# Rounding the memory's weights on ScalarE, and first tile pairs stored in order of use

## The edit

In `mem_k` and `mem_v`, from the second round on, ScalarE writes the high part of each unit and GpSimd only the low part. ScalarE's queue takes these copies in among its other work: its copies of keys and values, and in the third and fourth round the join's `x_hi`. The weights for the phases that begin with `tile_pair` are laid out anew for their first round: first half of tile a, first half of tile b, second half of a, second half of b. `tile_pair` then uses the units in the order 0, 1, 2, 3 and gives each one free after its last product, where it used 0, 2, 1, 3 and gave the last three free at the end. VectorE's waits for the first tile follow this.

```diff
-            nc.gpsimd.tensor_scalar(hi, raw, 1.0, 0.0, ALU.mult, ALU.add).then_inc(S("units_hi"), 1)
+            if not scalar_rounds(ph, r):
+                nc.gpsimd.tensor_scalar(hi, raw, 1.0, 0.0, ALU.mult, ALU.add).then_inc(S("units_hi"), 1)
+        def scalar_rounds(ph, r):
+            return ph.name in ("mem_k", "mem_v") and not first(r)
+        def act_unit_hi(act, ph, r, j):
+            n, at = ph.units[j], sum(ph.units[:j])
+            if j == 0:
+                act.wait_ge(*due(f"raw{r % 2}", r // 2 * 16 + (8 * ph.base + 16 * (r % 2))))
+            act.wait_ge(units_used, ph.used(r - 1, j))
+            act.wait_ge(*due("units_hi", 4 * (ph.base + r) + j))
+            nc.scalar.activation(WH[:, SLOT[j]:SLOT[j] + n, :], RAW[:, r % 2, at:at + n, :], ACT.Copy).then_inc(S("units_hi"), 1)
+        def pair_tile(ph, r, i):
+            return ph.used(r, 2 + i if first(r) else 2 * i + 1)
@@ tile_pair
-                    j, t = 2 * i + k // 4, k % 4
+                    j, t = 2 * (k // 4) + i, k % 4
...
-                    if j == 0 and t == 3:
+                    if t == 3:
                         last.then_inc(units_used, 1)
-            last.then_inc(units_used, 3)
@@ dve_b_in, dve_ffn_up, and in the same way the queries of dve_mem_kv
-                dve.wait_ge(units_used, ph.used(r, 1))
+                dve.wait_ge(units_used, pair_tile(ph, r, 0))
@@ act_mem_keys
             for k in range(4):
+                for j in (2 * (k % 2), 2 * (k % 2) + 1):
+                    act_unit_hi(act, PMK, 1 + k // 2, j)
                 act_mem_key(act, k)
             def before(k):
...
+                if k < 2:
+                    for j in (2 * k, 2 * k + 1):
+                        act_unit_hi(act, PMK, 3, j)
                 if k < 4:
                     act_mem_key(act, 4 + k)
@@ act_mem_kv
+            for j in range(7):
+                act_unit_hi(act, PMV, 1 + j // 4, j % 4)
             values(0)
-            act_join(act, "mx", "s4", "mem_pre", lambda k: values(1) if k == 4 else None)
+            act_unit_hi(act, PMV, 2, 3)
+            def before(k):
+                if k < 4:
+                    act_unit_hi(act, PMV, 3, k)
+                elif k == 4:
+                    values(1)
+            act_join(act, "mx", "s4", "mem_pre", before)
@@ layout of b_in, ffn1_up, ffn2_up and mem_q: _paired in place of _tiles
+def _paired(w, order):
+    t = _tiles(w, order)
+    k = w.shape[0] // P
+    halves = t[0].reshape(P, 2, 2, k // 2, P).transpose(0, 2, 1, 3, 4).reshape(1, P, -1)
+    return np.concatenate([halves, t[1:]])
```

More of the change, by code:

```diff
@@ L827, in body @@
                     dve.wait_ge(*due("s1_rb", 1))
-                dve.wait_ge(units_used, PB.used(r, 1))
+                dve.wait_ge(units_used, pair_tile(PB, r, 0))
                 nc.vector.tensor_tensor(B_XB[:, parity, XB0:XB0 + SEQ], PS[2 * parity], RB[:, :], ALU.mult).then_inc(S("b_xb"), 1)
@@ L2037, in queries @@
                 for i in range(2):
-                    dve.wait_ge(units_used, PMQ.used(r, 2 * i + 1))
+                    dve.wait_ge(units_used, pair_tile(PMQ, r, i))
                     nc.vector.scalar_tensor_tensor(out=MQ[:, r * 2 + i, :], in0=PS[2 * parity + i], scalar=MHD ** -0.5, in1=RB[:, :], op0=ALU.mult, op1=ALU.mult).then_inc(S("mq"), 1)
@@ L2299, in layout @@
     w = i["b_w_in"][0]
-    a["b_in"] = _tiles(w, [(m, KB + m) for m in range(KB)])
+    a["b_in"] = _paired(w, [(m, KB + m) for m in range(KB)])
     a["b_gates"] = np.stack([i["b_gate_a_w"][0], i["b_gate_x_w"][0]], 1).transpose(2, 0, 1, 3).reshape(P, -1)
@@ L2304, in layout @@
         both = np.concatenate([i[f"{f}_w_gate_2"][0], i[f"{f}_w_up_2"][0]], 1)
-        a[f"{f}_up"] = _tiles(both, [(m, KF + m) for m in range(KF)])
+        a[f"{f}_up"] = _paired(both, [(m, KF + m) for m in range(KF)])
         a[f"{f}_down"] = _singles(i[f"{f}_w_down_2"][0])
@@ L2322, in layout @@
     a["mem_k"], a["mem_v"] = _tiles(kv[:, :D], pairs), _moving(kv[:, D:])
-    a["mem_q"], a["mem_o"] = _tiles(i["mem_w_q_2"][0], pairs), _tiles(i["mem_w_o_2"][0], pairs)
+    a["mem_q"], a["mem_o"] = _paired(i["mem_w_q_2"][0], pairs), _tiles(i["mem_w_o_2"][0], pairs)
     a["mem"] = i["mem_2"][0].T.reshape(KD, P, MEM).transpose(1, 0, 2)
```

## The program it belongs to

```python
def second_block(x, mem, ...):
    h = x
    f = swiglu(rms_norm_2(h, ffn1_pre_norm), ffn1_w_gate, ffn1_w_up, ffn1_w_down)
    h = h + 0.5 * rms_norm_2(f, ffn1_post_norm)
    mixed = hybrid_mixer(rms_norm_2(h, mix_pre_norm), w_in, ...)
    h = h + rms_norm_2(mixed @ w_out, mix_post_norm)
    c = memory_cross_attention(rms_norm_2(h, mem_pre_norm), rms_norm_2(mem, mem_kv_norm),
                               mem_w_q, mem_w_kv, mem_w_o)
    h = h + rms_norm_2(c, mem_post_norm)
    f = swiglu(rms_norm_2(h, ffn2_pre_norm), ffn2_w_gate, ffn2_w_up, ffn2_w_down)
    h = h + 0.5 * rms_norm_2(f, ffn2_post_norm)
    return h

def memory_cross_attention(h, m, w_q, w_kv, w_o):
    q = (h @ w_q).reshape(B, S, 4, 256)
    k, v = jnp.split(m @ w_kv, 2, axis=-1)     # 256 rows of memory
    ...
```

## The kernel as it stood

| What | us |
|---|---|
| median of three runs (2026.05 to 2029.21) | 2027.11 |
| the profiled execution, and its span | 2029.64, 2027.7 |
| TensorE busy, share of the span | 1928.6, 95% |
| GpSimd busy, share of the span | 1325.9, 65% |
| ScalarE busy, share of the span | 439.4, 22% |
| TensorE at L354 waiting for weights' low parts (L292): total, longest of two waits | 4.1, 3.3 |
| TensorE at L392 waiting for the join's last sum (L456), once | 2.1 |
| one product of the phase of the keys, 128x256 | 0.12 |
| one product of the phase of the values, 128x512 | 0.23 |
| the same where the clock had fallen (from 1493.65 us on) | 0.43 |
| one ScalarE copy of 128x512 (L1960) | 0.60 |

### Profiler output for the unedited kernel

The page is one execution under the profiler, slowest core; times in us unless marked ns, Lnnn a source line. Parts: engine busy times, 40 slices in busy tenths (PEclk is TensorE's granted clock), DMA queues, the critical chain, the costliest instruction groups (busy, mean ns, idle before and its releaser), DMA issues.

```text
span 2027.7 us, 25757 instructions
## 1 busy us (share of the span) xinstructions
PE 1928.6 (95%) x8740; PEld 1538.7 (76%) x8740; DVE 875.8 (43%) x1480; ACT 439.4 (22%) x787; POOL 1325.9 (65%) x1305
## 2 busy tenths in 40 slices
PE   7999999999999999999999999898989979999996
PEld 6778888877777888888877656596866758888885
DVE  5166762288834222240455773754253162222102
ACT  3011111066621111110211333122222231111000
POOL 6666667667586777766876773342773467777764
PEclk9999999999999999999999998798999989999998
DMA  4222223322133222232221110000221112223321
GB/s 169 103 84 83 83 103 125 118 95 83 52 101 123 83 103 103 98 111 81 104 93 64 62 63 21 1 1 22 104 104 63 58 48 103 103 83 111 114 86 41
DMA packets 24545, 169.82 MB, mean 84 GB/s; under 512 B 2720, under 2 KB 2848, under 8 KB 6432
## 3 DMA queue, kind: packets, MB, share of 16 engines
q1 hardware_dynamic: 22896, 159.92, 21.9%
q10 hardware_dynamic: 1584, 9.05, 1.2%
HBM read 166.86 MB, written 2.10 MB: 83 GB/s over the span
## 4 chain that ended last, share of the span: by engine, by line
PE 86%; DVE 6%; POOL 3%; ACT 2%; issue 2%; DMA 0%; POOLq 0%; ACTq 0%; DVEq 0%
PE bank L339 21%; PE bank L341 21%; PE bank L340 21%; PE bank L375 2%; POOL weights_lo L292 2%; PE bank L376 2%; PE bank L377 2%; PE bank L1745 1%; PE bank L1441 1%; POOL weights_hi L290 1%; PE bank L1266 1%; PE bank L1267 1%; PE bank L1268 1%; PE bank L1758 1%; PE bank L1763 1%
## 5 line engine op out<-in xcount | busy, mean ns | idle before, releaser
L292 POOL TENSOR_TENSOR weights_lo<-raw_weights,weights_hi 128x512 fp32r<-128x512 f32 (+3 forms) x592 | 812.8, 1373 | 49.5
L290 POOL TENSOR_SCALAR weights_hi<-raw_weights 128x512 fp32r<-128x512 f32 (+3 forms) x592 | 399.3, 675 | 469.0 <-PE bank L341 378.9
L339 PE MATMUL bank<-x_hi,weights_hi 128*128 128x512 f32 x1344 | 533.8, 397 | 1.9 <-DVE temps L1358 1.9
L341 PE MATMUL bank<-x_lo,weights_hi 128*128 128x512 f32 x1344 | 524.1, 390 | 0.0
L340 PE MATMUL bank<-x_hi,weights_lo 128*128 128x512 f32 x1344 | 524.1, 390 | 0.0
L339 PEld LDWEIGHTS bank<-x_hi,weights_hi 128*128 128x128 f32 x1344 | 253.1, 188 | 58.1 <-issue 4.8
L340 PEld LDWEIGHTS bank<-x_hi,weights_lo 128*128 128x128 f32 x1344 | 253.1, 188 | 56.2 <-issue 4.6
L341 PEld LDWEIGHTS bank<-x_lo,weights_hi 128*128 128x128 f32 x1344 | 252.9, 188 | 53.4
L339 PE MATMUL bank<-ffn_y_hi,weights_hi 128*128 128x512 f32 x352 | 137.5, 391 | 1.6 <-DVE temps L934 1.6
L341 PE MATMUL bank<-ffn_y_lo,weights_hi 128*128 128x512 f32 x352 | 137.0, 389 | 0.0
L340 PE MATMUL bank<-ffn_y_hi,weights_lo 128*128 128x512 f32 x352 | 137.0, 389 | 0.0
(11 more groups left out here) (368 smaller groups left out, 2910.9 us busy)
## 6 DMA issues: line engine op xcount, KB each, us to landing
raw_weights<-in_ffn_up SPq DMA_DIRECT2D x44, 1024.0 KB, 4.8
raw_weights<-in_ffn_down SPq DMA_DIRECT2D x16, 1408.0 KB, 5.9
raw_weights<-in_a_ug SPq DMA_DIRECT2D x16, 1024.0 KB, 4.7
raw_weights<-in_b_in SPq DMA_DIRECT2D x12, 1024.0 KB, 4.7
raw_weights<-in_a_out SPq DMA_DIRECT2D x8, 1024.0 KB, 4.8
raw_weights<-in_a_v SPq DMA_DIRECT2D x7, 1024.0 KB, 4.8
raw_weights<-in_b_out SPq DMA_DIRECT2D x8, 768.0 KB, 4.2
raw_weights<-in_gdn_qkv SPq DMA_DIRECT2D x6, 1024.0 KB, 4.8
```

The lines of the kernel that those rows point to most:

```text
L290: nc.gpsimd.tensor_scalar(hi, raw, 1.0, 0.0, ALU.mult, ALU.add).then_inc(S("units_hi"), 1)
L292: nc.gpsimd.tensor_tensor(lo, raw, hi.bitcast(F32), ALU.subtract).then_inc(units_ready, 1)
L339: nc.tensor.matmul(ps, wh, xh[:, k, :], start=k == 0, stop=False)
L341: last = nc.tensor.matmul(ps, wh, xl[:, k, :], start=False, stop=k == last_k)
```

## On the chip

Change in run time: -0.38%.

Over 20 executions of each, the changed kernel took 2021.5 us in the median (2017.68 to 2026.71) and the kernel before 2029.43 us (2026.05 to 2035.69). The ratio is 0.9962, with a 95% interval of 0.9955 to 0.9969: some 7.7 us, or 0.38%, faster (the two medians differ by 7.9 us).

What follows compares the result with a forecast made beforehand. The prediction took TensorE to bound the whole kernel, with the changed phases' waits running through GpSimd. From 2027.1 us it took off 8.5 (values) and 3.5 (keys), giving 2015.1 us, with 2010 to 2020 in 8 of 10 cases.

Steps and rivals of the forecast that it cites:

- 8.5 us at the values: Query tile pair behind the values' join: follows the low parts, sum at about 1497.5 us, 8.5 us saved.
- GpSimd bound the phases, and behind them the join decides: Keys' and values' phases: waits run through GpSimd; each could end some 7 us earlier, but the join then decides.
- the prediction had 1.5: Query tile pair behind the values: ends about 1.5 us behind the join's last low part.
- that both joins would start sooner: Joins at values and keys: start about 1.9 us and about 1 us earlier.
- The saving of 0.6 us a unit: Keys' and values' phases: ScalarE writes 12 of 16 units' high parts, some 12 x 0.6 = 7 us each.
- that the keys bring 3.5 us, all that the join gains: Keys' join: about 1 us from an earlier start, most of 2.05 us and smaller ScalarE waits; 3.5 us taken.
- that the new order brings nothing more: Reordered tile pairs: no gain beyond the 8.5 us; at the other three, weight waits are absent or small.
- The rival named in the prediction: Both joins: ScalarE's queue delays roundings 1 us a tile, half clock costs 4 us; about 2032 us; slower: 0.03.

## Review

### Why the prediction was wrong

The prediction gave 2015 us, within 2010 to 2020, 12.0 us below a time before of 2027.1: 8.5 us at the values and 3.5 at the keys. Measured were 2021.5 against 2029.4 us, 7.7 us less. The direction was right and the size was not; 2.3 us of the miss are that the median of 20 executions before lies above that of three.

**The main cause.** The measured gain comes from the pair of query tiles behind the memory's values, which waited for weights and now follows the activations. With the keys' part left out, the ScalarE rounding of the values and the new order of the pair take the stretch from the mixer's last copy to the first query from 54.50 to 47.43 us, and the whole kernel to a ratio of 0.9972 (0.9959 to 0.9984), 5.7 us, of the 0.9962 that the whole change reaches. Before, TensorE stopped for the second tile's weights and came back at 0.43 us a product; after, the last products of the pair wait for low parts of the activations. One line of TensorE's timeline before, and two after:

```profile
1492.86 0.80 PE L354 MATMUL bank<-x_hi,weights_hi 128*128 128x512 f32 x1 [3.29 <-POOL weights_lo L292]
...
1489.94 0.50 PE L372 MATMUL bank<-x_hi,weights_hi 128*128 128x512 f32 x1 [0.79 <-DVE x_lo L462]
1492.72 0.50 PE L372 MATMUL bank<-x_hi,weights_hi 128*128 128x512 f32 x1 [1.12 <-DVE x_lo L462]
```

**Right: GpSimd bound the phases, and behind them the join decides.** Before, TensorE waited 0.2 to 0.7 us for each of the last six units of the values, from 1475.31 us on; after the change these waits are gone, and the pair's last products start at the low parts of the join. Between the join's last low part and the sum behind the pair there were 1505.89 - 1497.96 = 7.9 us before and 1495.62 - 1493.92 = 1.7 us after; the prediction had 1.5.

**Wrong: that both joins would start sooner,** by 1.9 us at the values and 1 us at the keys, since the second round would end sooner. They start 12.69 us (before) and 12.70 us (after) behind the mixer's last copy, and 13.08 us in both behind the feed-forward's. In the first two rounds GpSimd did not bind: it had units ready from the stage before, and TensorE went through the second round of the values without a wait (1464.71, the sum's start, to 1471.11, the spread's: 6.4 us, of which 0.9 are the sum and 24 products of 0.23 us are 5.5). The saving of 0.6 us a unit was counted for twelve units, some 7 us a phase, and only from the third round on did it shorten anything: the phases ended 3.5 us (keys) and 4.4 us (values) sooner. The missing 1.9 us are more than the whole miss at the values, 8.5 against 7.0; the join itself became 0.8 us shorter, which was not forecast and gave part back.

**Wrong: that the keys bring 3.5 us, all that the join gains.** The join behind the keys ended 1.86 us sooner and not 3.5: its start did not move, and VectorE's waits for ScalarE in it fell from 3.8 to 1.5 us in all. Nor is the gain what the join gains. The keys' phase ended 3.5 us sooner (28.07 against 24.58 us to its last copy), so TensorE reached the sum of squares early, waited 4.1 us there in the place of 2.1, and came back at 0.43 us a product, with a granted clock of 0.76 from 1021 to 1035 us where it had been 0.86 from 1022.4 on. From that sum to the end of the stretch it then took 21.7 us, where it had been 20.2. So 0.3 us of the 3.5 forecast were left in this trace, and 1.0 with the keys' rounding alone, whose total cannot be told from none (0.9995, 0.9981 to 1.001). How much of this is the longer wait's doing is open: two kernels with the keys as before, which waited 2.1 us, also took 21.7 us from the sum to the end of the stretch, and the keys' rounding alone, with 4.12 us of waiting, took 21.0. With the sum moved behind two more units, so that TensorE has work, there is no wait and no half clock in the stretch, the same rounding is worth 3.9 us there, and the kernel with the whole change goes down to 0.9939 (0.9921 to 0.9957). The Trainium skill, "TensorE: Matmul & The Clock Gate", Part 1, says that the array's default is the throttled state and that activity releases it; the trace agrees, with 0.43 us a product behind the wait of 4.1 us and 0.23 us later on.

**Half right: that the new order brings nothing more.** At the other three pairs nothing was gained, as forecast: TensorE waits for weights at none of them, before or after. At the query pair the forecast gave the whole 8.5 us to the early rounding and did not ask what the old order leaves. With the values' rounding alone TensorE still stops 3.30 us for the second tile's first unit, which stands third in the old order, and the stretch is 48.87 us; with the order alone it is 49.43; with both, 47.4. The parts do not add. With either alone TensorE works without a pause from the second tile's first unit to the sum, which comes 4.0 us (rounding) and 2.4 us (order) behind the end of the join's last low part; with both, the pair waits for those low parts, and the sum comes 1.7 us behind the last.

**Missed: what comes back behind the queries.** The prediction put nothing there. From the first query to the end, the kernel before and the two others with the old values and the old order (the keys' rounding alone, the late sum alone) take 513.7 us each; the values' rounding alone 515.1, that with the new order 515.2, the new order alone 516.0, the whole change 516.8, and 516.9 with the late sum. In the whole change VectorE falls back by 1.6 us in the memory's attention, by 1.1 at one low part of the join ahead of the second feed-forward and by 0.6 at the sum behind it, and 0.2 come back later. In the attention the same 78 products take longer at a lower granted clock. From 38 to 66 us behind the first query, before and after (columns as in the stretches above):

```profile
1551.97:1580.07 28.10, 21.63 (x78) 12.16 (x78) 12.57 (x44) 11.40 (x37) 0.00 (x0) 1.00 0.00 1
1541.70:1569.80 28.10, 23.24 (x78) 12.81 (x78) 11.89 (x42) 10.04 (x33) 0.00 (x0) 0.94 0.00 1
```

The new order alone and the whole change with the late sum show this too, the other kernels do not (21.63 or 21.64 us at 1.00); why the clock fell in these three, no run shows. In the join, the low part took 1.80 us in the place of 0.75 (its lines are in the last section), TensorE waited 2.05 us for it, and then worked at a granted clock of 0.77 from 1640.5 to 1648 us, where the same stretch before has 1.00. The new order can cost a low part in a second way: two units are given free after the fourth activation tile and not one, GpSimd rounds both one behind the other, and its second low part comes ahead of one of VectorE's. From the timeline of the kernel in which only the keys' part is left out:

```profile
1652.36 0.62 POOL L291 TENSOR_SCALAR weights_hi<-raw_weights 128x512 fp32r<-128x512 f32 x1
1653.07 1.26 POOL L293 TENSOR_TENSOR weights_lo<-raw_weights,weights_hi 128x512 fp32r<-128x512 f32 x1
1653.26 1.62 DVE L462 SCALAR_TENSOR_TENSOR x_lo<-residual,vecs,x_hi 128x512 fp32r<-128x512 f32 x1
```

VectorE's low part takes 1.62 us there in the place of 0.75. The join is paced by VectorE, so these 0.9 us are still there at the sum behind it. The changed stretches of the two profiled executions add up to 7.01 + 0.31 - 3.07 = 4.3 us, less than the 7.7 us of twenty executions each (6.3 to 9.1); which part of the difference these two traces lack stays open.

**The rival named in the prediction did not come about.** ScalarE's copies waiting for used units were to hold the join back by 1 us a tile; at the keys one such delay grew, from 1.00 to 1.52 us ahead of the first low part, and the others went away. Its price was also added up loosely: eight tiles in both joins and 4 us of half clock, on top of 2015.1, give 2035 us and not about 2032.

### What to carry to other kernels

When a shared stage of preparation is made faster, look for the next operation on the bottleneck engine that waits for something which has not become faster; here a sum placed between two rounds turned 2 of 3.5 us of earlier work into a longer wait, with products at the half clock behind it, and with the sum two units later the gain came through. Count a saving per unit only over the rounds in which the trace shows a wait for that unit; rounds prepared ahead save nothing. Storing data in the order of its use and giving it free early is worth what the first missing piece costs, but an earlier release also starts its refill earlier, possibly into an engine that now matters more.

### What the runs showed of the hardware

In these traces, which of VectorE and GpSimd starts first decides which of them pays, down to a hundredth of a microsecond. At the same low part of the join ahead of the second feed-forward, the kernel before had VectorE 0.11 us ahead: 0.75 us for VectorE, 1.80 for GpSimd. In the whole change GpSimd was 0.01 us ahead:

```profile
1640.12 1.27 POOL L293 TENSOR_TENSOR weights_lo<-raw_weights,weights_hi 128x512 fp32r<-128x512 f32 x1
1640.13 1.80 DVE L462 SCALAR_TENSOR_TENSOR x_lo<-residual,vecs,x_hi 128x512 fp32r<-128x512 f32 x1
```

This is 1 us of join for a start that differs by a tenth. The kernel with only the values' rounding changed, whose code there is that of before, lost the same microsecond (1.79 us, with GpSimd 0.02 us ahead). The Trainium skill, "SBUF — State Buffer", section "SBUF: two separate sides", calls the pair of ports that the two engines share an exclusive lock, taken for a whole instruction by a GpSimd operation or by a VectorE operation with two SBUF inputs, whichever starts first. The trace agrees: 1.80 us is the 1.27 of the other and something over half a microsecond, not a slower pace of both.

ScalarE's copy of a 128x512 unit took 0.63 us and GpSimd's 0.62: the move costs nothing in length. ScalarE's busy time grew by 14.3 us for 24 copies, and at the values it held nothing up: the join there was 0.8 us shorter than before.
